# Sliding attention's values projected with the weights stationary, and loads reordered ahead of it

## The edit

The values of the sliding attention are made like its keys: the weights' columns are stationary and the 320 tokens move, so each of the 16 steps has four groups of three products (2 of keys, 2 of values) where it had two such groups and nine products of 256 columns with the tokens stationary. The result lies with the tokens in the columns; it is scaled by `rs_w` on VectorE into `Q["p"]`, transposed in six pieces by TensorE between the memory's steps (`vtr`) and copied to `vs` by ScalarE. The loads of z tiles 4 and 5 no longer wait for `mm_done` at `N_Z`; the first half of `xs_raw` is issued behind z tile 5 and the second behind z tile 15, both ahead of all q tiles. The splits of the first `skv` tiles (`kva`) come in slot 7 and not 5. The DeltaNet's value products wait for the eviction of the values' bank alone, its query products for that of the queries'. The wait for the memory's values moves from the output projection to the memory's query projection.

```diff
@@ -283,7 +283,7 @@
             if s < 8:
                 out.append(("q", 8 + s))
                 out.append(("xs", s))
-            if s == 5:
+            if s == 7:
                 out.append(("kva", 0))
             if s == 8:
                 out.append(("qev", 0))
@@ -295,8 +295,8 @@

 
     two = lambda kind, j: [(kind, j), (kind, j + 1)]
-    chain = [two("rb", 0), two("ub", 0), two("qs", 0), two("ob", 0), two("rb", 2), two("ub", 2), two("qs", 2), two("ob", 2),
-             [("on", 0)], [("msum", 0), ("qt", 0)]]
+    chain = [two("rb", 0), two("ub", 0), two("qs", 0), two("ob", 0), two("rb", 2), two("ub", 2), two("qs", 2), two("ob", 2) + [("vtr", 0)],
+             [("on", 0), ("vtr", 1)], [("msum", 0), ("qt", 0)]]
     steps = [[] for _ in range(2 * PAIRS + 4)]
     for j in range(PAIRS):
         for kind, s in (("sc", 2 * j), ("pt", 2 * j + 3), ("po", 2 * j + 5)):
@@ -604,7 +604,7 @@
             h, k, j = e // (2 * KD), e // 2 % KD, e % 2
             n = N_DN + e // 4
             if k == 0 and h > 0:
-                pe.wait_ge(S("raw"), 2 * h - 1 + j)
+                pe.wait_ge(*((S("raw_v"), h) if j else (S("raw"), 2 * h - 1)))
             if h == 0:
                 pe.wait_ge(S("xl_done"), k + 1)
             wh, wl = w_parts(pe, n)
@@ -617,6 +617,8 @@
                     ins.then_inc(S("keys_mm"), 1)
                 return

+            if k == 0 and h > 0:
+                pe.wait_ge(S("raw"), 2 * h)
             pe.matmul(ps[2][:, 0:2 * BW], parts[0][:, 0:DH], xq[:, k, :], start=st, stop=False, skip_group_check=True)
             ins = pe.matmul(ps[2][:, 0:BW], parts[1][:, 0:DH], xq[:, k, 0:BW], start=False, stop=sp_, skip_group_check=True)
             if k % 2:
@@ -801,17 +803,8 @@
                     parts = wh[:, kk * 512:(kk + 1) * 512], wl[:, kk * 512:(kk + 1) * 512]
                     st, sp_ = k == 0, k == KD - 1
                     xs_ = XS["xs"]
-                    for g in range(KV):
-                        pass_all(pe, parts, g * DH, [(ps[g][:, 0:TS], xs_[:, k, 0, :], xs_[:, k, 1, :], True)], st, sp_)
-                    for t in range(3):
-                        m = min(P, TS - t * P)
-                        bank, c0 = (2, t * 256) if t < 2 else (3, 0)
-                        o = ps[bank][0:m, c0:c0 + KV * DH]
-                        xa, xb = (xs_[:, k, part, t * P:t * P + m] for part in range(2))
-                        vh, vl = parts[0][:, KV * DH:], parts[1][:, KV * DH:]
-                        pe.matmul(o, xa, vh, start=st and t != 1, stop=False, skip_group_check=True)
-                        pe.matmul(o, xa, vl, start=False, stop=False, skip_group_check=True)
-                        ins = pe.matmul(o, xb, vh, start=False, stop=sp_, skip_group_check=True)
+                    for g in range(2 * KV):
+                        ins = pass_all(pe, parts, g * DH, [(ps[g][:, 0:TS], xs_[:, k, 0, :], xs_[:, k, 1, :], True)], st, sp_)
                     if kk:
                         ins.then_inc(S("mm_done"), 1)

@@ -1022,6 +1015,7 @@
                         dve.wait_ge(S("ctap"), head)
                     ins = dve.tensor_tensor(B["raw"][:, j, :, mid], blocks(ps[j][:, :]), rs, ALU.mult)
                     if j:
+                        ins.then_inc(S("raw_v"), 1)
                         rows, own = ps[2][:, 2 * EDGE:2 * (EDGE + OWN)].rearrange("p (s n) -> p s n", s=2), rs_own[:, mid]
                         dve.tensor_tensor(B["raw_q2"][:, :, mid], rows, own.unsqueeze(1).to_broadcast([P, 2, OWN]), ALU.mult)
                         for part in range(2):
@@ -1380,7 +1374,7 @@
             elif kind == "m":
                 if e == 0:
                     pe.wait_ge(*once("ks"))
-                    pe.wait_ge(S("vs"), 1)
+                    pe.wait_ge(S("vst"), 1)
                 pe.wait_ge(S("m_lo"), e + 1)
                 parts = w_parts(pe, N_MKV + e)
                 mm, st, sp_ = MM["mem"][:, e % R_M], e == 0, e == KD - 1
@@ -1399,6 +1393,18 @@
                 pe.wait_ge(S("o_sum"), PAIRS)
                 pe.matmul(ps[7][:, 0:MT], ones, macc[:, 0:2, :].rearrange("p c n -> p (c n)"), start=True, stop=True)\
                     .then_inc(once("m_sum")[0], 1)
+            elif kind == "vtr":
+                if e == 0:
+                    pe.wait_ge(S("vst"), 1)
+                    pe.wait_ge(S("new8"), PAIRS)
+                else:
+                    pe.wait_ge(S("vs"), 1)
+                for t in (range(2) if e == 0 else (2,)):
+                    m = min(P, TS - t * P)
+                    for g in range(KV):
+                        c0 = t * KV * DH if e == 0 else 0
+                        ins = pe.transpose(ps[6][0:m, c0 + g * DH:c0 + (g + 1) * DH], Q["p"][:, g, t * P:t * P + m], ident)
+                ins.then_inc(S("vtr"), 1)
             elif kind == "mcol":
                 pe.wait_ge(S("rs_m"), 1)
                 pe.wait_ge(S("s_read"), PAIRS)
@@ -1411,6 +1417,7 @@
                     ins = pe.transpose(ps[4][:, j * P:(j + 1) * P], ysb[:, j, :], ident)
                 ins.then_inc(once("y_tr")[0], 1)
             elif kind == "qt":
+                pe.wait_ge(S("vs"), 2)
                 for j in range(PAIRS):
                     ins = pe.transpose(ps[6][:, j * P:(j + 1) * P], XS["q_rows"][:, j * DH:(j + 1) * DH], ident)
                 ins.then_inc(once("qt")[0], 1)
@@ -1452,6 +1459,8 @@
             elif kind == "qm":
                 if e % 4 == 0:
                     pe.wait_ge(S("n32"), e // 4 + 1)
+                if e == 0:
+                    pe.wait_ge(S("mv"), 1)
                 w = w_whole(pe, N_QM + e)
                 pass_halves(pe, w, 2, Q["n32"][:, 2 * e, :], Q["n32"][:, 2 * e + 1, :], e == 0, e == KD // 2 - 1)
             elif kind == "w":
@@ -1459,7 +1468,6 @@
                 k += e // KD * KD // 2
                 if e == 0:
                     pe.wait_ge(*once("mk"))
-                    pe.wait_ge(S("mv"), 1)
                     pe.wait_ge(S("yp"), 1)
                 if e == KD:
                     pe.wait_ge(S("yp"), 2)
@@ -1535,12 +1543,12 @@

     def scalar_post(act, ahead, st):
         for kind, e in own_events():
-            if kind == "kvev":
-                act.wait_ge(S("mm_done"), N_MKV)
-                for t in range(3):
-                    m = min(P, TS - t * P)
-                    bank, c0 = (2, t * 256) if t < 2 else (3, 0)
-                    ins = act.activation(vs[0:m, t, :], ps[bank][0:m, c0:c0 + KV * DH], ACT.Copy, scale=B["rs_v"][0:m, t:t + 1])
+            if kind == "vtr":
+                act.wait_ge(S("vtr"), e + 1)
+                if e == 0:
+                    ins = act.activation(vs[:, 0:2, :].rearrange("p t c -> p (t c)"), ps[6][:, :], ACT.Copy)
+                else:
+                    ins = act.activation(vs[0:TS - 2 * P, 2, :], ps[6][0:TS - 2 * P, 0:KV * DH], ACT.Copy)
                 ins.then_inc(S("vs"), 1)
             elif kind == "ub":
                 act.wait_ge(S("ub"), e + 1)
@@ -1644,6 +1652,9 @@
                 for g in range(KV):
                     ins = dve.tensor_tensor(ks[:, g, :], ps[g][:, 0:TS], B["rs_w"][:, :], ALU.mult)
                 ins.then_inc(once("ks")[0], 1)
+                for g in range(KV):
+                    ins = dve.tensor_tensor(Q["p"][:, g, :], ps[KV + g][:, 0:TS], B["rs_w"][:, :], ALU.mult)
+                ins.then_inc(S("vst"), 1)
             elif kind == "rb":
                 dve.wait_ge(S("rb"), e + 1)
                 dve.wait_ge(S("vt"), H + 1)
@@ -1767,14 +1778,13 @@

         for n in range(4, N_Z + 4):
             w_load(sp, n, a["w_dn"][n] if n < N_Z else a["w_z"][n - N_Z])
-        sp.wait_ge(S("mm_done"), N_Z)
         for n in range(4, KD):
             w_load(sp, N_Z + n, a["w_z"][n])
-        for n in range(KD):
-            w_load(sp, N_Q + n, a["w_q"][n])
-            if n in (1, 5):
-                q = n // 4
+            if n in (5, KD - 1):
+                sp.wait_ge(S("mm_done"), N_Z)
+                q = n // 8
                 sp.dma_start(XS["xs_raw"][:, 8 * q:8 * q + 8, :], a["xs"][:, 8 * q:8 * q + 8, :]).then_inc(S(f"x_in{q}"), 16)
+        plain(N_Q, KD, "w_q")
         sp.wait_ge(S("kn"), H)
         sp.dma_start(bias[:, :, :], a["bias"]).then_inc(S("bias_in"), 16)
         sp.dma_start(wmask[:, :], a["wmask"]).then_inc(S("bias_in"), 16)
```

## The computation

```python
n = rmsnorm(h, norm_mix_g)                      # (512, 2048)
proj = n @ w_in                                 # q, k, v, z, gates of the DeltaNet; q, k, v of the attention
y_dn = bidir_gated_deltanet(short_conv(qkv_dn), z_dn, ...)   # 8 heads, chunks of 64, a scan each way
y_sw = window_gqa(q_sw, k_sw, v_sw, sink, bias)              # softmax(q k^T * d**-0.5 + bias, sink) @ v
h = h + concat([y_dn, y_sw]) @ w_out
h = h + memory_cross_attn(rmsnorm(h), rmsnorm(mem), w_q, w_kv, w_o)    # 256 memory tokens, 4 heads
f = rmsnorm(h)
h = h + (silu(f @ w_gate) * (f @ w_up)) @ w_down             # width 5632
return rmsnorm(h)
```

## Baseline

| what | us or share |
|---|---|
| time, median of 3 runs (lowest, highest) | 1030.15 (1028.63, 1030.34) |
| the profiled execution: its time | 1037.3 |
| its span, slowest core (core 5); all cores | 1035.5; 1024.9 to 1035.5 |
| PE, DVE, ACT, POOL busy | 85%, 38%, 25%, 13% |
| DMA over the span | 224 GB/s |
| 380 to 400 us: PE busy, granted clock, DMA share, GB/s | 20.00, 1.00, 0.87, 278 |
| 400 to 420 us | 15.61, 0.83, 1.01, 327 |
| 420 to 440 us | 11.59, 0.76, 0.75, 262 |
| 440 to 460 us | 20.00, 0.84, 0.75, 263 |
| 460 to 480 us | 20.00, 1.00, 0.27, 81 |
| 520 to 540 us | 18.76, 0.98, 0.42, 120 |
| 540 to 560 us | 20.00, 0.83, 1.02, 333 |

### Its profile

The page is one execution under the profiler, slowest core; times in us unless marked ns, Lnnn a source line. Parts: engine busy times, 40 slices in busy tenths (PEclk is TensorE's granted clock), DMA queues, the critical chain, the costliest instruction groups (busy, mean ns, idle before and its releaser), DMA issues.

```text
span 1035.5 us, 14345 instructions; the slowest of 8 cores (1024.9 to 1035.5 us)
## 1 busy us (share of the span) xinstructions
PE 881.8 (85%) x5620; PEld 492.7 (48%) x5620; DVE 396.2 (38%) x853; ACT 263.7 (25%) x501; POOL 129.7 (13%) x243
## 2 busy tenths in 40 slices
PE   2998999999999998699999989987677677677675
PEld 2776777777777743298786343322122122122121
DVE  5965876867768664546652011000000000000001
ACT  5544435254352441422443021000000000000001
POOL 5621122112221120023500000000000000000000
PEclk9898999999999999789998887899999999999998
DMA  8532222222222179863758999999999999999996
GB/s 248 195 90 62 61 70 85 77 63 77 66 89 78 51 234 297 274 224 98 246 135 310 324 329 334 319 341 320 343 327 329 336 325 337 327 341 328 329 340 220
DMA packets 67108, 232.43 MB, mean 224 GB/s; under 512 B 9312, under 2 KB 9568, under 8 KB 66016
## 3 DMA queue, kind: packets, MB, share of 16 engines
q1 hardware_dynamic: 67040, 231.51, 68.7%
HBM read 230.95 MB, written 0.52 MB: 224 GB/s over the span
## 4 chain that ended last, share of the span: by engine, by line
PE 52%; DMA 34%; DVE 7%; ACT 2%; POOL 2%; issue 1%; SPq 0%; DVEq 0%; POOLq 0%
DMA w_more<-w_down 14%; PE ps L586 13%; DMA w_more<-w_g 10%; PE ps L594 8%; PE ps L597 6%; PE ps L595 6%; DMA w_more<-w_up 4%; PE ps L662 2%; DMA w_raw<-w_down 2%; DMA w_raw<-w_g 2%; PE ps L771 2%; DMA w_raw<-w_q 1%; PE ps L777 1%; PE ps L762 1%; DVE w_lo L568 1%
## 5 line engine op out<-in xcount | busy, mean ns | idle before, releaser
L586 PE MATMUL ps<-w_more,n 128*64 128x512 f32 x592 | 156.7, 629 | 43.7 <-DMA w_more<-w_up 26.8
L594 PE MATMUL ps<-xhl,w_hi 128*128 128x512 f32 x256 | 124.1, 485 | 22.9 <-DVE w_lo L568 19.6
L586 PE MATMUL ps<-w_more,hid 128*64 128x512 f32 x304 | 83.9, 645 | 33.0 <-DMA w_more<-w_down 32.8
L586 PEld LDWEIGHTS ps<-w_more,n 128*64 128x64 f32 x592 | 34.8, 139 | 158.2 <-DMA w_more<-w_up 68.3
L568 DVE TENSOR_TENSOR w_lo<-w_raw,w_hi 128x768 fp32r<-128x768 f32 (+1 forms) x81 | 87.5, 1081 | 47.5 <-ACT w_hi L561 46.6
L597 PE MATMUL ps<-xhl,w_lo 128*128 128x512 f32 x256 | 103.2, 403 | 0.0
L595 PE MATMUL ps<-xhl,w_hi 128*128 128x512 f32 x256 | 103.1, 403 | 0.0
L1728 DVE TENSOR_SCALAR usb<-ps,st 128x512 f32<-128x512 f32 x11 | 8.3, 751 | 198.6 <-PE ps L586 198.6
L561 ACT ACTIVATE w_hi<-w_raw 128x768 fp32r<-128x768 f32 (+1 forms) x81 | 71.8, 886 | 44.5 <-PE ps L621 17.6
L1638 ACT ACTIVATE gT<-ps 128x256 f32<-128x256 f32 x11 | 4.2, 384 | 285.8 <-PE ps L1522 285.8
L594 PEld LDWEIGHTS ps<-xhl,w_hi 128*128 128x128 f32 x256 | 49.8, 194 | 39.5 <-issue 24.2
(11 more groups left out here) (333 smaller groups left out, 1495.3 us busy)
## 6 DMA issues: line engine op xcount, KB each, us to landing
w_more<-w_down SPq DMA_DIRECT2D x76, 512.0 KB, 18.7
w_more<-w_up SPq DMA_DIRECT2D x73, 512.0 KB, 19.0
w_more<-w_g SPq DMA_DIRECT2D x70, 512.0 KB, 19.3
w_raw<-w_dn SPq DMA_DIRECT2D x64, 384.0 KB, 3.2
w_more<-w_out SPq DMA_DIRECT2D x26, 512.0 KB, 11.4
w_raw<-w_g SPq DMA_DIRECT2D x18, 512.0 KB, 19.0
w_raw<-w_z SPq DMA_DIRECT2D x16, 512.0 KB, 5.2
w_raw<-w_q SPq DMA_DIRECT2D x16, 512.0 KB, 10.5
```

Source lines behind the costliest of these rows:

```text
L586: ins = pe.matmul(ps[bank][half_rows[half], :], x_half, sides[:, half], start=start, stop=stop)
L594: pe.matmul(o, wh, h_, start=start and clears, stop=False, skip_group_check=skip)
```

## Expected

Limits in turn: TensorE to 366 us, transfers from about 388 to 434, TensorE from 439 to 485; weights stream behind 540. Savings of 2.5 + 4.0 + 2.2 = 8.7 us gave 1021.5 us, range 1015 to 1027.

## On the chip

The edit saved 1.1% of the run time.

The kernel with the change takes 1018.12 us (median of 12 runs, 1016.26 to 1032.82), the kernel before 1030.24 us beside it (12 runs, 1027.82 to 1040.01). The ratio is 0.9891, with a 95% interval of 0.9854 to 0.9927: about 12 us or 1.1% faster.

The account below looks back on a forecast made before the run.

Parts of the forecast that it names:

- Transfers, forecast at 4.0 us for 1280 KB taken out of the full stretch: First half of xs issued at about 366.6 us, not 389.8 amid the q tiles: 4.0 us saved at 327 GB/s.
- The 7.9 us wait of TensorE for the scan's `nb`: TensorE's wait for nb, behind ScalarE's wait for xs, should go; the transfers keep the gain at about 4 us.
- Part returns as longer waits for w_q: Part of the nb wait returns at w_q, now 4.6 us, because xs's second half lies ahead of all q tiles.
- Waits of the value products for the query bank: DeltaNet stage: value products no longer wait for the query bank; most of 3.1 us goes, counted as 2.5 us.
- Value products, 2.9 us saved and 0.7 given back: Six 320-column products replace nine of 256 in 16 steps, saving 2.9 us; six transposes return about 0.7, leaving 2.2.
- An earlier TensorE moves the whole stream, and the end, by the same amount: Transfers before 540 us wait for buffers TensorE frees, so an earlier TensorE should move that stream and the end equally.
- The way to the slower side: Starved q products, scan chain bare in shorter skv steps, transposes delaying attention: some 12 us cost, 1033 us; slower's chance 0.04.

## Review

### Why the prediction was right, and where its steps missed

The direction was right and the size fell in the range: 1021.5 us was forecast, in a range of 1015 to 1027, and 1018.1 was measured, 12.1 us less than before where 8.7 were forecast. That the forecast came so near is in part luck, as two errors went against each other: 2.5 us were counted that did not come, and a part worth 4.4 us was not counted.

The main cause of the gain is the earlier landing of the attention's weights and that ScalarE no longer holds up other work while it waits for them. With the new order of loads and the splits' new slot alone, the median span of the cores was 7.9 us shorter (ratio of the times 0.9898, with an interval of 0.9803 to 0.9993). The values' new form alone brought 2.7 us and the split DeltaNet waits none (0.3 us longer); the intervals of these two take in 1. The parts make 10.3 us; by the same measure the whole change has 1013.4 us where the kernel before had 1024.2 on one chip and 1026.8 on another, 10.8 to 13.4 us less, so a remainder of 0.5 to 3.1 us is not explained by the parts and is about what these runs can resolve.

- **Transfers, forecast at 4.0 us for 1280 KB taken out of the full stretch: right.** With both halves of xs behind the last z tile and all else of the load changes and the splits' move in place, the second tile of the attention's weights landed 62.8 us after the first z product and the attention's first key product came after 65.0; with the first half behind z tile 5 it was 58.4 and 60.2 us, so 4.4 and 4.8 us less. The kernel before had issued that half at 389.8 us, amid the q tiles, and the changed one did at 363.4.
- **The 7.9 us wait of TensorE for the scan's `nb`, ascribed to ScalarE waiting for xs: wrong cause, and the part of the change that mattered was overlooked.** ScalarE stood at the first split of the attention's weights, 6.45 us until the tile had landed at 424.6 us, with `nb` right behind it at 427.2. That is core 1 of the kernel before, where TensorE's wait was 7.2 us. Both halves of xs had landed there by 404.7 us, before its first rounding on ScalarE at 410.57. With the loads moved and the splits left where they were the wait was 8.5 us. Moving the splits by two slots brought 4.4 us more with the new loads and 3.5 to 4.0 us with the old ones, both counted from the first z product to the attention's first key product. The traces say why: from the start of the second split to that product passed 6.1 to 6.3 us on every core with the splits in the old place and 1.9 us in the new one. The forecast gave it no term, and it is more than the whole 3.4 us by which the forecast fell short. The Trainium skill, "TensorE: Matmul & The Clock Gate", section "Architectural detail: the array is 16× 32×32, not 1× 128×128", says that ScalarE works through its queue strictly in order; the trace agrees, with `nb` starting when the second split, from 426.10 us and 1.06 us long, ended.
- **"Part returns as longer waits for w_q": wrong place.** On core 5 TensorE's wait for the q tiles fell from 4.6 to 2.3 us. What returned was a wait of 5.6 us for `q_rows`, the query rows that ScalarE copies right behind the moved splits: the weights' landing still sets when the attention's products start.
- **Waits of the value products for the query bank, counted as 2.5 us: wrong.** These waits went (2.9 us on core 1, 3.1 on core 5), but those for `zb`, which the scan takes from VectorE, rose from 1.9 to 5.1 us on core 1, and the kernel with only this part took as long as before (median span of the cores 1024.5 against 1024.2 us). The wait moved to the scan's next input, which was not ready any sooner.
- **Value products, 2.9 us saved and 0.7 given back: the right mechanism, with the price of the transposes too high.** Six products of 0.147 us for nine of 0.12 make 3.2 us in 16 steps; the attention's key and value steps took 41.1 us with the whole change and 44.3 without this part, and on cores at full granted clock throughout 39.8 us with this part alone and 42.8 without it. No row priced the 0.7 us for the transposes. The memory's steps, which hold them, took 67.4 us with the whole change and 68.1 without this part (from 469.8 to 537.2 and from 472.1 to 540.2), but with a granted clock of 1.00 and 0.98; on cores at full clock in both, the stretch from the end of the attention's steps to that of the memory's took 70.1 us with the transposes and 69.9 without. The Trainium skill, same page, section "Back-to-back issue gap", has for a single warm matmul about N / 2.4 + 2.5 ns, from which 136 ns for 320 columns and 109 for 256 would be estimated; here 147 and 120 were measured, so the ratio nearly agrees and the level is 11 ns higher. The same section of the Trainium skill says that in a sustained stream this formula counts too much for wide products; in this stream it counts too little, and the measurement decides.
- **"An earlier TensorE moves the whole stream, and the end, by the same amount": the direction was right, the amount too high.** Against the kernel with only the DeltaNet waits changed, the output projection ended 14.4 us earlier (569.1 against 583.5) and the span 11.4 us (1013.9 against 1025.3). With the loads and splits alone it was 9.9 and 6.5 us, with the values' new form alone 6.7 and 2.1. So 3.0 to 4.6 us were lost behind the output projection, where weights stream: with the whole change 2.7 of the 3.0 before the FFN's `w_down` products. Core 5 of the kernel before and of the changed one shows the same: PE's idle time ahead of its `w_more,n` products, whose weights are streamed, rose from 43.7 to 52.9 us, and the transfers' share of the chain that ended last from 34% to 39%.
- **The granted clock was not in the forecast.** Of the 14.4 us, 8.9 came up to the attention's first key product, 2.9 in its steps and 3.0 behind them, with 0.4 lost before; the last 3.0 go with the clock. From the end of the attention's steps to that of the output projection it took 102.0 us with the values' new form, alone or with the rest, and 105.0 without, and a core of the old form at full clock there took 102 too. On core 1 of the kernel with only the DeltaNet waits changed the clock was at 1.2 GHz for 3.4 us right behind a wait of 1.7 us for `mk` ahead of the output projection; with the values' new form alone that wait was 1.5 us on this core and the clock stayed at 2.4 GHz there on all eight cores. Why is not shown: the wait for the memory's values had moved away from there too, and on one of the eight cores of the whole change the clock still fell.
- The way to the slower side did not come: the q products were not starved (0 to 2.3 us of waits for `w_q` by core), and the memory's steps did not wait on the transposes (on core 1, from 480 to 580 us, no wait of TensorE is for them).

What stays open: how much of the gain up to the attention's first key product is the granted clock. It was 0.83 and 1.00 at 420 to 440 and 440 to 460 us on core 5, where the kernel before had 0.76 and 0.84, but core 1 of the kernel before had 0.83 and 1.00 there too, and no run held it fixed. With the loads and splits alone, the core with the latest landing of the weights (60.9 us after the first z product, the others 57.8 to 59.9) also had the lowest mean clock up to the first key product (0.94, the others 0.97 to 1.00), and which of the two brings the other is not shown.

### What to carry to other kernels

Where transfers run full for a stretch, look for bytes in it that could have left in the lull before it, and price them at the measured rate: 4.0 us by the rate were 4.4 to 4.8 in the traces. For a wait on an engine that works in order, read the waiting engine's own timeline just ahead of the late instruction: the one that held it up is named there, and moving that one instruction past the work it blocks can be worth as much as the transfer itself, here 4.4 us. A wait that is removed in front of a step whose other input is not ready either brings nothing; look for the next releaser before counting it.

### What the runs showed of the hardware that was not expected

A product of 320 columns with a new weight load cost 0.147 us and one of 256 columns 0.12 us, at full granted clock, though each has its own load of 128 x 128 weights that the profile shows as 0.19 us. The loads' records overlap, and the loads did not set the pitch: 64 more columns made it 0.027 us longer, which is 0.42 ns a column and leaves about 12 ns a product that does not go with the columns (an estimate from these two pitches). The wait that TensorE lost before the query rows came back as a wait for `zb` to within half a microsecond on every core read: on core 1, 2.9 us went and 3.2 came.
